# Router transposes copied in two halves, integer index comparison, and norm before split in layer 0

## The edit

In layer 0 ScalarE normalises tile 0 before it splits the first half of the first weight unit; in layer 1 the order stays. In the router the four transposes of tile 1 go into two banks, two in each, and each pair has its own semaphore step, its own copy on VectorE and its own two router matmuls. The copies stand right behind the addition to `xs` and before the product that makes `h2`. The three `keep_warm` matmuls between the transposes and the router matmuls are gone. `low_h2(0, 0)` stands before the second tile's addition, and for this `h2_h` of tile 0 is made in two halves. The indices `gi` and `ei` are compared as they are, without the copies to float `gf` and `ef`.

```diff
@@ -96,7 +96,7 @@
         self.join()
 
 
-DVE_LINKS = 129
+DVE_LINKS = 127
 
 
 def build(nc, stream, experts, x, small, blockdiag, norm_rows, tables, masks, out):
@@ -152,7 +152,6 @@
         g8, e16 = sb("g8", [P, NT, 8]), sb("e16", [P, NT, NE])
         gm, em = sb("gm", [P, NT, 8]), sb("em", [P, NT, 8])
         gi, ei = sb("gi", [P, NT, 8], u32), sb("ei", [P, NT, 8], u32)
-        gf, ef = sb("gf", [P, NT, 8]), sb("ef", [P, NT, 8])
         other, oh = sb("other", [P, NT, NE]), sb("oh", [P, 2, NT, NE])
         rs = sb("rs", [P, 12, NT])
         sel, comb, rank = sb("sel", [P, NT, NE], f32r), sb("comb", [P, NT, NE]), sb("rank", [P, NT, NE + 2])
@@ -429,10 +428,13 @@
                 rounds = more * MORE if l else 0
                 for half, t in [(0, 0), (1, 0), (0, 1), (1, 1)] if l == 0 else [(0, 0), (0, 1), (1, 0), (1, 1)]:
                     squares(l, half, t)
-                split_first(l, 0)
+                if l:
+                    split_first(l, 0)
                 eng.wait_ge(rstd_ready, l * 3 + 1)
                 nc.scalar.activation(xn[:, 0, :], xs[:, 0, :], ACT.Copy, scale=rstd[:, 0:1]
                                      ).then_inc(xn0_ready, 1)
+                if not l:
+                    split_first(l, 0)
                 split_first(l, 1)
                 eng.wait_ge(cur_ready, l * 2 + 2)
                 for c in range(8):
@@ -580,7 +582,7 @@
                         if p == W_UNITS - 1:
 
                             for n in range(2):
-                                eng.wait_ge(x2T_done, l * 4 + n + 1)
+                                eng.wait_ge(x2T_done, l * 5 + n + 1)
                                 nc.scalar.activation(s2[:, 512 * n:512 * n + 512],
                                                      pair[1][:, 512 * n:512 * n + 512], ACT.Copy
                                                      ).then_inc(x2T_ready, 1)
@@ -591,13 +593,14 @@
                                          accum_out=ss_half[:, 1, t:t + 1]).then_inc(ss_half_ready, 1)
                     if t == 0:
 
-                        eng.wait_ge(x2T_done, l * 4 + 3)
+                        eng.wait_ge(x2T_done, l * 5 + 3)
                         nc.scalar.activation(x2T[:, 4:8, 0:P], bank[0].rearrange("p (c n) -> p c n", c=4), ACT.Copy
                                              ).then_inc(x2T_ready, 1)
                     eng.wait_ge(rstd_ready, l * 3 + t + 2)
                     eng.wait_ge(h2_ready, l * 2 + t + 1)
-                    nc.scalar.activation(h2_h[:, t, :], h2[:, t, :], ACT.Copy, scale=rstd[:, t:t + 1]
-                                         ).then_inc(h2_high, 1)
+                    for cols in ((slice(0, 512), slice(512, D)) if t == 0 else (slice(0, D),)):
+                        nc.scalar.activation(h2_h[:, t, cols], h2[:, t, cols], ACT.Copy, scale=rstd[:, t:t + 1]
+                                             ).then_inc(h2_high, 1)
 
                 for t in range(NT):
                     eng.wait_ge(gneg_ready, l + 1)
@@ -820,6 +823,14 @@
                 nc.vector.tensor_scalar(sp[:, 6, :], acc, -4.0, None, ALU.mult).then_inc(sp_ready, 1)
                 nc.vector.tensor_scalar(sp[:, 7, :], acc, 4.0, None, ALU.mult).then_inc(sp_ready, 1)
 
+                def low_h2(t, half):
+
+                    cols = slice(512 * half, 512 * half + 512)
+                    eng.wait_ge(h2_high, l * 3 + (3 if t else half + 1))
+                    nc.vector.scalar_tensor_tensor(h2_l[:, t, cols], h2[:, t, cols], rstd[:, t:t + 1],
+                                                   h2_h[:, t, cols].bitcast(f32), ALU.mult, ALU.subtract
+                                                   ).then_inc(h2_low, 1)
+
                 for u in range(3, W_UNITS + 1):
                     if u < W_UNITS and u - 2 not in PA_STEPS:
                         split_w(l, u)
@@ -987,25 +998,20 @@
                                 if t == 0:
                                     eng.wait_ge(wo_tile0, l + 1)
                                 else:
+                                    low_h2(0, 0)
                                     eng.wait_ge(w_used, done)
                                 nc.vector.tensor_tensor(xs[:, t, 512:D], xs[:, t, 512:D],
                                                         pair[b][:, t * 512:(t + 1) * 512], ALU.add
                                                         ).then_inc(x_mixed, 1)
+                                if t:
+                                    for n, tail in enumerate((bank[1], bank[0])):
+                                        eng.wait_ge(x2T_done, l * 5 + 4 + n)
+                                        nc.vector.tensor_copy(x2T[:, 4 + 2 * n:6 + 2 * n, P:S],
+                                                              tail[:, 0:S].rearrange("p (c n) -> p c n", c=2)
+                                                              ).then_inc(x2T_ready, 1)
                                 eng.wait_ge(x_mixed, l * 3 + t + 2)
                                 nc.vector.tensor_tensor(h2[:, t, 512:D], xs[:, t, 512:D], nrow[:, 512:D], ALU.mult
                                                         ).then_inc(h2_ready, 1)
-                def low_h2(t, half):
-
-                    cols = slice(512 * half, 512 * half + 512)
-                    eng.wait_ge(h2_high, l * 2 + t + 1)
-                    nc.vector.scalar_tensor_tensor(h2_l[:, t, cols], h2[:, t, cols], rstd[:, t:t + 1],
-                                                   h2_h[:, t, cols].bitcast(f32), ALU.mult, ALU.subtract
-                                                   ).then_inc(h2_low, 1)
-
-                eng.wait_ge(x2T_done, l * 4 + 4)
-                nc.vector.tensor_copy(x2T[:, 4:8, P:S], bank[1].rearrange("p (c n) -> p c n", c=4)
-                                      ).then_inc(x2T_ready, 1)
-                low_h2(0, 0)
                 for t in range(NT):
                     eng.wait_ge(logits_done, l * 2 + t + 1)
                     eng.wait_ge(rstd_ready, l * 3 + t + 2)
@@ -1028,18 +1034,16 @@
 
                 top8(g8, gm, gi)
                 chain.join()
-                chain.link(nc.vector.tensor_copy(gf[:, :, 0:1], gi[:, :, 0:1]))
                 chain.link(nc.vector.tensor_tensor(other[:, :, :], group_of.unsqueeze(1).to_broadcast([P, NT, NE]),
-                                                   gf[:, :, 0:1].to_broadcast([P, NT, NE]), ALU.not_equal))
+                                                   gi[:, :, 0:1].to_broadcast([P, NT, NE]), ALU.not_equal))
                 chain.step(nc.vector.scalar_tensor_tensor(e16[:, :, :], other[:, :, :], NEG, lg[:, :, EG:20],
                                                           ALU.mult, ALU.add))
                 top8(e16, em, ei)
                 chain.join()
-                chain.link(nc.vector.tensor_copy(ef[:, :, 0:2], ei[:, :, 0:2]))
                 for n in range(2):
                     chain.step(nc.vector.tensor_tensor(
                         oh[:, n, :, :], index_of.unsqueeze(1).to_broadcast([P, NT, NE]),
-                        ef[:, :, n:n + 1].to_broadcast([P, NT, NE]), ALU.is_equal))
+                        ei[:, :, n:n + 1].to_broadcast([P, NT, NE]), ALU.is_equal))
                 chain.join()
 
                 nc.vector.tensor_tensor(sel[:, :, :], oh[:, 0, :, :], oh[:, 1, :, :], ALU.add
@@ -1216,9 +1220,10 @@
 
                 eng.wait_ge(x_mixed, l * 3 + t + 2)
                 for c in range(4):
-                    ins = nc.tensor.transpose(bank[t][:, c * P:(c + 1) * P], xs[:, t, (4 + c) * P:(5 + c) * P],
-                                              ident[:, :])
-                ins.then_inc(x2T_done, 1)
+                    dst = bank[0][:, c * P:(c + 1) * P] if t == 0 else bank[1 - c // 2][:, c % 2 * P:(c % 2 + 1) * P]
+                    ins = nc.tensor.transpose(dst, xs[:, t, (4 + c) * P:(5 + c) * P], ident[:, :])
+                    if c == 3 or (t and c == 1):
+                        ins.then_inc(x2T_done, 1)
 
             def route(t, ks):
                 for k in ks:
@@ -1229,7 +1234,7 @@
             def route_first(l, t):
 
                 eng.wait_ge(rw_ready, l + 1)
-                eng.wait_ge(x2T_ready, l * 4 + 2)
+                eng.wait_ge(x2T_ready, l * 5 + 2)
                 route(t, range(4))
 
             def keep_warm(count, b=1, rows=att_l[:, 512:1024]):
@@ -1429,12 +1434,13 @@
                                                  start=kb == 0 and g == 0, stop=kb == 1 and g == GROUPS - 1)
                             ins.then_inc(pv_done, 1)
 
-                eng.wait_ge(x2T_ready, l * 4 + 3)
+                eng.wait_ge(x2T_ready, l * 5 + 3)
                 route(0, range(4, KD)).then_inc(logits_done, 1)
                 transpose_tile(l, 1)
-                keep_warm(3, 0)
-                eng.wait_ge(x2T_ready, l * 4 + 4)
-                route(1, range(4, KD)).then_inc(logits_done, 1)
+                for n in range(2):
```

(3 more changed lines are left out.)

## What the kernel has to compute

```python
def hybrid_layer(x, ...):
    h = rmsnorm(x, norm1)
    proj = h @ w_in
    ...
    x = x + mixed @ w_out
    h2 = rmsnorm(x, norm2)
    x = x + moe_ffn(h2, ...)
    return x

def moe_ffn(h, wg, bg, we, be, w_gate, w_up, w_down):
    g_logits = (xt @ wg + bg).astype(jnp.float32)
    g_idx = jnp.argmax(g_logits, axis=-1)
    ...
    e_sel = jnp.take_along_axis(e_logits, g_idx[:, None, None], axis=1)[:, 0]
    top_v, top_i = lax.top_k(e_sel, TOP_K_IN_GROUP)
    ...
    for e in range(N_EXPERTS):
        act = jax.nn.silu(xt @ w_gate[e]) * (xt @ w_up[e])
        out = out + combine[:, e:e + 1] * (act @ w_down[e])
```

## The kernel as it stood

| what | value |
|---|---|
| time, median of 3 runs | 1067.06 us (1066.98 to 1068.11) |
| the profiled execution: its time, its span | 1067.03 us, 1064.9 us |
| TensorE busy | 1039.1 us, 98% |
| VectorE busy | 521.9 us, 49% |
| ScalarE busy | 399.5 us, 38% |
| TensorE's share of the chain that ended last | 87% |
| TensorE's granted clock, 8.5 to 11.8 us, in which it runs no matmul | 1.00 |
| the same, 11.8 to 14 us, 14 to 17 us, 17 to 21 us | 0.76, 0.61, 1.00 |
| first matmul of the first unit (L1144) | 14.04 us |
| `low_h2(0, 0)` in layer 0 (L1001) | 311.09 us, for 0.74 us |
| first gather matmul (L1189), layer 0 and layer 1 | 317.71 us and 841.88 us |

### Its profile

One profiled execution on the slowest core, in us unless ns is written; L12 is line 12 of the kernel. 1 busy time (PEld: TensorE's weight loads), 2 busy tenths in 40 slices (PEclk: granted clock), 3 DMA queues, 4 the chain that ended last, 5 costly groups with the idle time before them and its releaser, 6 DMA issues.

```text
span 1064.9 us, 14225 instructions
## 1 busy us (share of the span) xinstructions
PE 1039.1 (98%) x6092; PEld 725.9 (68%) x6092; DVE 521.9 (49%) x735; ACT 399.5 (38%) x532; POOL 8.0 (1%) x24
## 2 busy tenths in 40 slices
PE   7999999999999999999999999999999999999996
PEld 7988889999883434343398888999998734343432
DVE  6859857756751111111187697587566511111112
ACT  5675446654421111111175744475543211111112
POOL 0000000000000000000000000000000000000000
PEclk9999999999999999999999999999999999999999
DMA  9444544345978999999955355333478899999994
GB/s 352 169 150 163 192 161 157 118 152 206 375 316 320 427 429 425 430 426 428 390 200 193 123 195 200 128 116 154 159 259 364 325 376 426 428 427 426 430 427 178
DMA packets 28871, 301.41 MB, mean 283 GB/s; under 512 B 3200, under 2 KB 3840, under 8 KB 4992
## 3 DMA queue, kind: packets, MB, share of 16 engines
q1 hardware_dynamic: 28080, 296.73, 69.5%
q10 hardware_dynamic: 720, 3.67, 0.9%
HBM read 299.34 MB, written 1.05 MB: 282 GB/s over the span
## 4 chain that ended last, share of the span: by engine, by line
PE 87%; DMA 6%; DVE 3%; issue 1%; ACT 1%; SPq 0%; DVEq 0%; POOL 0%; ACTq 0%; POOLq 0%
PE pS L1250 27%; PE pair L1129 8%; PE pair L1131 8%; PE pair L1130 8%; PE pair L1166 7%; PE pair L1167 7%; PE pair L1168 7%; DMA vat<-experts 3%; DMA wide<-experts 3%; PE pair L1178 2%; PE pS L1339 2%; PE pO L1189 2%; PE pS L1352 1%; PE pO L1426 1%; PE pO L1409 1%
## 5 line engine op out<-in xcount | busy, mean ns | idle before, releaser
L686 DVE TENSOR_TENSOR split<-raws,split 128x2048 fp32r<-128x2048 f32 x86 | 196.6, 2290 | 109.7 <-ACT split L372 109.6
L372 ACT ACTIVATE split<-raws 128x2048 fp32r<-128x2048 f32 x86 | 164.6, 1917 | 34.0 <-PE pair L1168 15.7
L1129 PE MATMUL pair<-split,act_h 128*128 128x512 f32 x352 | 141.0, 401 | 0.5 <-DVE act_l L969 0.5
L1166 PE MATMUL pair<-act_h,split 128*128 128x256 f32 x480 | 138.1, 288 | 0.0
L1131 PE MATMUL pair<-split,act_l 128*128 128x512 f32 x352 | 137.3, 390 | 0.0
L1130 PE MATMUL pair<-split,act_h 128*128 128x512 f32 x352 | 137.2, 390 | 0.0
L1167 PE MATMUL pair<-act_l,split 128*128 128x256 f32 x480 | 135.7, 283 | 0.0
L1168 PE MATMUL pair<-act_h,split 128*128 128x256 f32 x480 | 135.7, 283 | 0.0
L1250 PE MATMUL pS<-wide,s 128*64 128x512 f32 x576 | 128.9, 595 | 4.9 <-DMA wide<-experts 3.6
L1250 PE MATMUL pS<-raws,s 128*64 128x512 f32 x544 | 121.8, 595 | 0.0
L1250 PEld LDWEIGHTS pS<-wide,s 128*64 128x64 f32 x576 | 39.6, 137 | 81.5 <-issue 71.1
(11 more groups left out here) (224 smaller groups left out, 1417.2 us busy)
## 6 DMA issues: line engine op xcount, KB each, us to landing
raws<-stream SPq DMA_DIRECT2D x88, 1024.0 KB, 4.8
wide<-experts SPq DMA_DIRECT2D x36, 2048.0 KB, 18.7
raws<-experts SPq DMA_DIRECT2D x34, 2048.0 KB, 17.7
vat<-experts SPq DMA_DIRECT2D x12, 2048.0 KB, 20.0
s<-experts SPq DMA_DIRECT2D x12, 2048.0 KB, 17.1
lru_full<-experts SPq DMA_DIRECT2D x2, 2048.0 KB, 8.2
vat<-blockdiag ACTq DMA_DIRECT2D x2, 1024.0 KB, 8.0
vat<-norm_rows ACTq DMA_DIRECT2D x3, 512.0 KB, 8.9
```

The lines of the kernel that those rows point to most:

```text
L372: nc.scalar.activation(high[:, s, :], raws[:, s, :], ACT.Copy).then_inc(high_ready, 1)
L686: nc.vector.tensor_tensor(low[:, s, :], raws[:, s, :], high[:, s, :].bitcast(f32), ALU.subtract).then_inc(low_ready, 1)
L1129: mm(outs[t], xh(k0 + k, t), high[:, slot, w], start=start and k == 0, stop=False)
L1166: mm(o, high[:, slot, w], xh[:, k, :], start=k == 0, stop=False)
```

## A guess before measuring

Single waits were taken to bind TensorE, busy for 98% of the span, with VectorE the path in the router. Start 1.3 us plus routers 1.6 us made 2.9 us, thus 1064.2 us; range 1063.2 to 1065.9.

## Timing with the edit

New time over old: 0.9972, so close to no change.

The changed kernel takes 1064.5 us (median of 14 runs, 1063.5 to 1065.58) against 1067.07 us for the kernel before, run beside it (14 runs, 1066.18 to 1068.88). The ratio is 0.9972, with a 95% interval of 0.9965 to 0.9979: between 2.2 and 3.7 us are gained. The profiled execution of the changed kernel took 1063.74 us, its span is 1061.9 us against 1064.9 us.

What follows compares the result with a forecast made beforehand.

Steps and rivals of the forecast that it cites:

- the start: Start of layer 0: norm first lets TensorE's transposes start about 1.6 us sooner, of which 1.3 us is kept.
- the two routers: Router of both layers, VectorE the path: 0.8 us gained per layer, 1.6 us in both.
- The start of the first unit: Layer 0: first-unit matmuls start at about 12.4 instead of 14.04 us, paced by ScalarE and granted clock; 1.3 us kept.
- The casts: Router: each of two dropped index casts saves its 0.17 us and the 0.2 us gap behind it.
- The half copies: Router: two half copies of some 0.35 us behind the addition; second tile's bias starts near 311.95, 0.4 us sooner.
- The second logits: Router: the second pair of logits should be done at about 311.6 us.
- The expert stream keeps the gain: Ahead of the experts: DMA ring full, waiting for TensorE, so transfers move forward with it; nearly all 2.9 us kept.
- The way to slower: Router without three warming matmuls: TensorE idles, clock falls, about 1 us per layer lost beyond the gain; 1068 us, slower 0.04.
- the share of 0.07: Ahead of the experts: the DMA is nearly idle, at 0.07 share.

## Looking back

### Why the prediction was right, and which of its steps missed

The forecast was 1064.2 us, in the range of 1063.2 to 1065.9; the kernel takes 1064.5 us. In the traces the start gave 1.76 us where 1.3 was forecast, and the two routers 1.19 us where 1.6 was forecast. So the total came out by luck: two errors of 0.4 to 0.5 us cancel.

**Main cause of the gain: in layer 0 the norm no longer waits behind a split that waits for weights.** With that order alone the kernel took 1065.41 us against 1067.58 us, and the second tile's addition at the end of layer 0's projections stood at 307.25 us instead of 309.05. The earlier start also keeps TensorE's clock up, which is part of this gain. The rest is the router's: with its change alone the kernel took 1066.24 us, and in the changed kernel the stretch from the second tile's addition to the first gather matmul fell from 8.66 to 8.08 us in layer 0 and from 8.67 to 8.06 us in layer 1.

**The start of the first unit: right in time, its worth mis-sized.** The first unit's matmuls were forecast at 12.4 us, 1.6 us sooner than before, and came at 12.35 us. The prediction kept 1.3 us of this, since they would "stay paced by ScalarE and by whatever clock is granted"; 1.76 us was kept. It put down nothing for what a better clock gives back, and that was the error. Before, TensorE stood idle from 8.2 to 11.8 us, and from 13 to 16 us its granted clock was 0.50, through the transposes' end and into the first unit. With the norm first it idles for 2.05 us, and the clock stays at 1.00. ScalarE does pace the first unit now: from its first matmul to the second unit it took 6.66 us at the full clock. But before, with the first 2 us of it at the lower clock, it had taken 6.72 us, so nothing of the earlier start was lost. What the clock is worth was measured by itself: in the kernel before with 14 more warming matmuls, whose results nothing reads, and the norm left in its place, the clock stayed at 1.00, the same stretch took 6.31 us and the addition came at 308.19 us, 0.86 us sooner. So an idle stretch had a second price behind the stretch itself. The Trainium skill, TensorE: Matmul & The Clock Gate, in Why this matters for your kernels, advises against long idle gaps of TensorE between bursts of matmuls because the clock then drops; this trace agrees, with 0.50 behind 3.6 us without a matmul.

**The casts: right.** Without the two index casts the stretch from the first MAX8 to `sel` fell from 2.92 to 2.51 us; forecast were 0.4 us, measured 0.41. The comparison of integers costs what that of floats did (0.19 us for `other` in both).

**The half copies: less than half of the forecast, and this step failed.** They were to bring the addition of the second tile's bias to its logits 0.4 us sooner, since "the reciprocal root of this tile ends at 311.65 and doesn't move". Seen from the second tile's addition it did move: it ended 2.60 us behind it before (309.05 to 311.65), and 3.01 us behind it after (307.29 to 310.30). The h2 product had moved into the time of GpSimd's power, which makes that root. VectorE's product ran from 309.19 to 309.87 us, the power started at 309.33 and took 0.97 us instead of 0.57, and the bias, which needs it, came 0.18 us sooner instead of 0.4. The second logits were mis-sized too, by less: forecast at 311.6, 2.55 us behind the addition, they were done 2.77 us behind it (310.06). With the product put ahead of the copies, over before the power starts, the power took 0.57 us again and the gather came 0.21 us sooner in layer 0 and 0.18 us in layer 1. Then the logits are the last to come, and the bias stands 2.91 us behind the addition, 0.38 us sooner than before: nearly the whole 0.4 us was to be had by keeping the product off the power. No gain in the time is shown for it, 1063.95 us against 1064.5, as the runs of either scatter by more.

The Trainium skill, SBUF — State Buffer, in Who interferes with whom, says that a VectorE instruction with two inputs in SBUF and a GpSimd instruction that reads SBUF contend, and that the one that comes second is held until the first is done. The product comes first by 0.14 us here and the power is longer by 0.40 us, while the product still runs for 0.54 us behind the power's start; the trace agrees in the direction, but the power is not longer by the whole of that. No run moved one of the product's operands out of SBUF, so that reason is not shown by itself. In the kernel before, the power started 0.01 us ahead of a VectorE instruction that also has two SBUF inputs (311.08 and 311.09), and there neither was slow: 0.57 us and 0.74 us, the same 0.74 us as that instruction takes elsewhere. A hold of the later one for the whole of the first is not seen there.

**The expert stream keeps the gain: right.** From the first gather matmul of layer 0 to the norm of layer 1 it took 217.91 us before and 217.95 us after, and from layer 1's gather to the end 223.02 and 222.9 us. The DMA is full in that stage (428 and 427 GB/s from 345 to 520 us), but its first transfers behind the router are issued 1.30 and 11.8 us behind the first gather matmul in both kernels, so it moves as a whole. The first of them waits for VectorE's last low part of h2, not for TensorE as the prediction had it; the next wait for the experts' matmuls. And the share of 0.07 that it read is that of the gather alone: in the router, from 310 to 316 us, the DMA still ran at 0.88.

**The way to slower: real, but not in the profile of the changed kernel.** The prediction named a fall of the clock in the router, where warming matmuls were taken away. In the changed kernel's profile the clock was 1.00 all through both routers. In the profile of the router's change alone it fell to 0.50 from 312 to 315 us in layer 0; 13 warming matmuls took 4.82 instead of 3.29 us, the rank's matmuls stood behind them, and the router took 8.74 us instead of 8.08. With two more matmuls put into the gap, the mean clock of the changed kernel no longer scattered (0.997 to 0.998, against 0.995 to 0.998), and the time did not move (1064.6 us). So the fall may cost some executions, but with a clock that holds the median came out no lower.

**What stays open.** The median lies 0.76 us above the profiled execution of the changed kernel. The traces put such differences into the expert stage, which in layer 0 took 217.9 to 218.6 us in seven profiles of kernels with the same experts, but no run varied that stage alone. The clock may have a share: of the changed kernel's 14 executions the seven with a mean clock of 0.998 have a median of 1063.74 us and the other seven one of 1064.67 us, but the eight with two more matmuls in the router, at 0.997 and 0.998, have 1064.6 us.

### What to carry to other kernels

Where an engine stands idle for data with a ready, short instruction behind it in its queue, and another engine waits for that instruction, turn the two; and if the waiting engine is TensorE, look at the granted clock behind the gap as well, for here the clock alone was worth 0.86 us with the old order, and the new order 1.76 us with the clock in it. When VectorE's work is moved, check what GpSimd does in the new place: an instruction that itself takes no longer can stretch GpSimd's, and a small one of GpSimd may be the one that everything waits for. Lay two traces on each other at marks that both have, and compare the distances between marks; the sum of two terms may come out while both are wrong.

### What had not been expected of the hardware

GpSimd's power on 128x1 elements took 0.97 us instead of 0.57 when a 128x512 product of VectorE with both operands in SBUF had started 0.14 us earlier, and 0.57 us beside the bias (128x20, one operand in PSUM), which had started 0.04 us earlier. The granted clock fell in the router of one profile (to 0.50, from 312 to 315 us) and stayed at 1.00 in the router of the changed kernel, whose instructions are the same there; so whether a thinly filled stretch loses its clock is not settled by the program alone.
